# Twenty fp32 projection groups and two latent projections turned into three-product fp32r groups

**Trace summary.** How to read it: one execution, slowest core, us unless ns; L and a number is a source line. 1 busy time by engine, 2 the same in 40 slices (tenths; PEclk the granted TensorE clock), 3 DMA queues, 4 the chain that set the end, 5 groups by cost and what they waited for, 6 DMA issues and landing times.

```text
span 753.5 us, 9245 instructions
## 1 busy us (share of the span) xinstructions
PE 687.4 (91%) x3308; PEld 408.9 (54%) x3308; DVE 453.6 (60%) x907; ACT 261.6 (35%) x490; POOL 109.0 (14%) x82
## 2 busy tenths in 40 slices
PE   2799999999899969999999897899999999999993
PEld 0355664445555536878998675544454445433531
DVE  0364227888666466545307755459877767775577
ACT  0501148886455433334323253122122212221111
POOL 2330001000000094304464600000000000000000
PEclk9899999999999976999999898899999999999997
DMA  9993377576000600030336407999999999999962
GB/s 339 366 296 117 113 260 249 204 276 251 4 0 1 223 0 2 1 112 1 113 136 230 165 1 270 341 396 393 394 396 395 393 392 393 395 396 394 393 239 84
DMA packets 77163, 171.84 MB, mean 228 GB/s; under 512 B 3032, under 2 KB 5696, under 8 KB 77120
## 3 DMA queue, kind: packets, MB, share of 16 engines
q1 hardware_dynamic: 74496, 167.52, 60.3%
q0 software_dynamic: 688, 1.57, 1.0%
q10 hardware_dynamic: 1936, 2.18, 0.8%
HBM read 169.53 MB, written 1.73 MB: 227 GB/s over the span
## 4 chain that ended last, share of the span: by engine, by line
PE 40%; DVE 6%; DMA 3%; issue 2%; ACT 1%; POOL 1%; DVEq 0%; SPq 0%; ACTq 0%
PE bank L1622 13%; PE bank L1663 7%; PE bank L1372 3%; DVE mem L887 3%; PE bank L1374 3%; PE bank L1373 3%; PE bank L1554 3%; DMA mem<-in_exp_w 2%; PE bank L1595 2%; POOL ring_r L607 1%; DMA mem<-in_w_o_mla 1%; PE bank L1583 1%; PE bank L1653 1%; PE bank L1636 1%; ACT mem L836 1%
## 5 line engine op out<-in xcount | busy, mean ns | idle before, releaser
L887 DVE TENSOR_TENSOR mem<-mem 128x512 f32<-128x512 f32 (+12 forms) x281 | 160.0, 583 | 42.3 <-ACT mem L711 15.5
L1426 PE MATMUL bank<-mem 128*128 128x384 f32 x384 | 127.6, 488 | 2.9 <-DVE mem L887 2.9
L1622 PE MATMUL bank<-mem 128*64 128x512 f32 x272 | 121.9, 600 | 1.9 <-DMA mem<-in_exp_w 1.1
L1623 PE MATMUL bank<-mem 128*64 128x512 f32 x272 | 121.9, 600 | 0.0
L1426 PEld LDWEIGHTS bank<-mem 128*128 128x128 f32 x384 | 71.6, 190 | 56.6 <-issue 6.7
L887 DVE TENSOR_TENSOR mem<-bank,mem 128x512 f32<-128x512 f32 (+1 forms) x110 | 71.9, 678 | 25.5 <-PE bank L1374 10.8
L607 POOL TENSOR_TENSOR ring_r<-mem,ring_r 128x1024 fp32r<-128x1024 f32 x28 | 68.7, 2480 | 82.4 <-ACT ring_r L671 82.1
L1622 PEld LDWEIGHTS bank<-mem 128*64 128x64 f32 x272 | 37.2, 138 | 79.9 <-issue 76.2
L1663 PE MATMUL bank<-mem 128*64 128x512 f32 x272 | 62.1, 598 | 1.5 <-ACT mem L846 1.5
L856 ACT ACTIVATE ye<-bank,mem 64x512 fp32r<-64x512 f32 x34 | 23.2, 682 | 66.2 <-PE bank L1663 65.8
L887 DVE TENSOR_TENSOR mem<-mem,bank 64x512 f32<-64x512 f32 x17 | 11.8, 692 | 57.2 <-ACT mem L836 57.1
(11 more groups left out here) (232 smaller groups left out, 1121.6 us busy)
## 6 DMA issues: line engine op xcount, KB each, us to landing
mem<-in_exp_w SPq DMA_DIRECT2D x102, 1024.0 KB, 14.1
mem<-in_w_mod SPq DMA_DIRECT2D x12, 2048.0 KB, 8.5
mem<-in_w_in SPq DMA_DIRECT2D x8, 2048.0 KB, 7.7
mem<-in_w_o_rnn SPq DMA_DIRECT2D x2, 2048.0 KB, 10.2
mem<-in_w_out SPq DMA_DIRECT2D x2, 2048.0 KB, 9.4
mem<-in_x_sample SPq DMA_DIRECT2D x2, 1024.0 KB, 9.4
mem<-in_w_o_mla SPq DMA_DIRECT2D x1, 2048.0 KB, 7.5
mem<-in_w_in SPq DMA_DIRECT2D x1, 1536.0 KB, 26.4
```

The source lines that it names most:

```text
L887: return dve.tensor_tensor(out, a, b, op, **kw)
L1426: mm = pe.matmul(b[:, 0:NTOK], w[:, f, P * (which % 4):P * (which % 4) + P], hT[:, f, :], start=(f == 0), stop=(f == KT - 1))
L1622: pe.matmul(banks[0][0:T, :], xk[:, f, :], w1[b][:, f, :], start=(f == 0), stop=(f == KT - 1))
L1623: mm = pe.matmul(banks[0][T:2 * T, :], xk[:, f, :], w3[b][:, f, :], start=(f == 0), stop=(f == KT - 1))
```

**Timings so far.**

| what | value |
|---|---|
| time, median of 3 (lowest to highest) | 760.65 us (757.78 to 761.59) |
| the profiled execution's own time, and its span | 755.51 us, 753.5 us |
| granted TensorE clock, mean of the span | 0.959 |
| TensorE busy | 687.4 us (91%) |
| VectorE busy | 453.6 us (60%) |
| ScalarE busy | 261.6 us (35%) |
| GpSimd busy | 109.0 us (14%) |
| ScalarE copy of 128 x 1024 into a high part, mean | 1.05 us (24 of them) |
| GpSimd subtraction of 128 x 1024 into a low part, mean | 2.48 us (28 of them) |

**Task.**

```python
def token_mixer(h, rnn_h0, ctx_ckv, ctx_krope, rope, lw):
    proj = h @ lw['w_in']      # (384 tokens, 1024) @ (1024, 4768)
    x_rnn, g_rnn, q_lat, kv_lat, k_rope, gate_logits = jnp.split(proj, list(SPLITS), axis=-1)
    y_rnn, h_final = rglru_branch(x_rnn, g_rnn, rnn_h0, lw)   # conv, gates, scan both ways, * gelu(g_rnn)
    q = (rms_norm(q_lat, lw['q_a_norm']) @ lw['w_uq'])...
    ckv = rms_norm(kv_lat, lw['kv_a_norm'])
    ...
    y_att = block_attention(q, k, v)
    gates = jax.nn.sigmoid(gate_logits).reshape(bsz, t_len, N_BRANCHES, D_MODEL)
    merged = gates[:, :, 0] * (y_rnn @ lw['w_o_rnn']) + gates[:, :, 1] * (y_att @ lw['w_o_mla'])
    return merged @ lw['w_out'], h_final, ckv, k_rope
```

**Modification.** Twelve groups (x_rnn 4 to 7 and all of g_rnn) and the eight merge gates 0 to 7, and the two latent projections, are computed as hi*hi + hi*lo + lo*hi in fp32r instead of one fp32 product. The high part of a weight group (a rounding copy into one of two buffers) is made by ScalarE for the twelve and the latents, and by GpSimd for the eight gates; the low part is written over the weights in the ring, by VectorE for the twelve and the latents, and by GpSimd for the gates. The high and low parts of hT are made ahead of x_rnn 0 by ScalarE and VectorE instead of late in attention. x_rnn 0 to 3 stay fp32. The recurrence's weights are packed in half the room, and their loads, and those of eight small rows, move from GpSimd's queue to SyncE's, ahead of the chunk of gates 0 to 3. The softplus columns are computed earlier on VectorE, and the first g_rnn chunk is loaded earlier.

```diff
+GROUPS = {"xrnn": range(4, 8), "gate": range(8), "grnn": range(8)}
+GROUP_BESIDE = {("xrnn", 2): ("xrnn", 4), ("xrnn", 3): ("xrnn", 5), ("xrnn", 4): ("xrnn", 6), ("xrnn", 5): ("xrnn", 7),
+                ("qlT", 0): ("grnn", 0), ("ckvT", 0): ("grnn", 1)}
+GROUP_BESIDE.update({("grnn", g - 2): ("grnn", g) for g in range(2, 8)})
...
-        lruw = view(at_kl, 32, P)
+        lruw = view(at_kl, 16, P)
...
-        hT_hi, hT_lo = blocks_r("hT_hi", at_q, KT), blocks_r("hT_lo", at_hT, KT)
+        hT_hi, hT_lo = blocks_r("hT_hi", at_hi, KT), blocks_r("hT_lo", at_hT, KT)
+        ring_g = [[rounded(f"ring_g{b}_{h}", ring_at[b] + SLOT // 2 * h, KT // 2, 512) for h in range(2)] for b in range(RING)]
+        group_hi = {kind: [rounded(f"{kind}_hi{b}", at + KT * P * b, KT, P) for b in range(2)]
+                    for kind, at in (("xrnn", at_q + 4096), ("gate", at_kl + 16 * P), ("grnn", at_bc))}
+        lat_hi = {"qlat": rounded("qlat_hi", at_q + 6144, KT, QL), "kvlat": rounded("kvlat_hi", at_y, KT, CK)}
+        lat_lo = {kind: [rounded(f"{kind}_lo{q}", ring_at[b] + 2 * n * q, 2, n) for q in range(KT // 2)]
+                  for kind, b, n in (("qlat", 2, QL), ("kvlat", 3, CK))}
...
+        def group_parts(kind, j):
+
+            slot, cols = slot_of((kind, j // 4)), slice(P * (j % 4), P * (j % 4) + P)
+            lows = [ring_g[slot][h][:, :, cols] for h in range(2)]
+            return view(ring_at[slot], KT, 512)[:, :, cols], group_hi[kind][j % 2], lows
+
+        def group_high_part(engine, kind, j):
+
+            raw, hi, _ = group_parts(kind, j)
+            slot = slot_of((kind, j // 4))
+            engine.wait_ge(loaded[slot], 16 * loads(chunk_no[(kind, j // 4)]))
+            if j - 2 in GROUPS[kind]:
+                engine.wait_ge(filled, done(kind, j - 2))
+            elif kind == "grnn":
+                engine.wait_ge(filled, done("lru", (15, 1)))
+            return raw, hi
+
+        def group_low_part(engine, kind, j):
+
+            raw, hi, lows = group_parts(kind, j)
+            n = GROUPS[kind].index(j)
+            engine.wait_ge(group_high[kind], n + 1)
+            for h in range(2):
+                f4 = slice(4 * h, 4 * h + 4)
+                engine.tensor_tensor(lows[h], raw[:, f4, :], hi[:, f4, :].bitcast(F32), ALU.subtract).then_inc(group_low[kind], 1)
...
+                if (kind, c) == ("gate", 0):
+                    lv = lruw.rearrange("p (j k) m -> p j k m", k=2)
+                    for d in range(2):
+                        for s, name in enumerate(("lru_wa", "lru_wx")):
+                            src = io[name][0, d].rearrange("(j h) k m -> h k j m", h=2)
+                            for hh in range(2):
+                                rows = 64 * (hh if s == 0 else 1 - hh)
+                                sp.dma_start(lv[rows:rows + 64, :, d, 64 * hh:64 * hh + 64], src[hh]).then_inc(lruw_in, 16)
...
+            def exchange(j):
+
                 pool.wait_ge(conv_done, j + 1)
                 if j >= SWAPS:
                     pool.wait_ge(filled, done("lru", (2 * (j - SWAPS) + 1, 1)))
-                for lo, hi in ((0, 64), (64, 128)):
+                for n, (lo, hi) in enumerate(((0, 64), (64, 128))):
                     pool.tensor_copy(xswap[lo:hi, j % SWAPS, :], xc[128 - hi:128 - lo, j, :]).then_inc(swapped, 1)
+                    pool.wait_ge(swapped, 2 * j + n + 1)
+
+            def group_split(j):
+
+                raw, hi = group_high_part(pool, "gate", j)
+                pool.tensor_copy(hi, raw).then_inc(group_high["gate"], 1)
+                group_low_part(pool, "gate", j)
+
+            for j in range(SWAPS):
+                exchange(j)
+            group_split(0)
+            for j in range(SWAPS, KT):
+                group_split(j - 3)
+                pool.wait_ge(group_low["gate"], 2 * (j - 3) + 2)
+                exchange(j)
+            for j in range(KT - 3, KT):
+                group_split(j)
...
+                    if f == KT - 1:
+                        for q in range(KT // 2):
+                            act.wait_ge(hT_ready["dve"], q + 1)
+                            act.wait_ge(*out_of("hT", 2 * q))
+                            act.wait_ge(hT_ready["act"], q + 1)
+                            act.wait_ge(*out_of("hT", 2 * q + 1))
+                            act.activation(hT_hi[q], hT[:, 2 * q:2 * q + 2, :], ACT.Copy).then_inc(hThi_ready, 1)
+                if kind != "grnn" and (kind, which) in GROUP_BESIDE:
+                    other = GROUP_BESIDE[(kind, which)]
+                    raw, hi = group_high_part(act, *other)
+                    act.activation(hi, raw, ACT.Copy).then_inc(group_high[other[0]], 1)
+                if kind == "xrnn" and which >= 5 and which < 7:
+                    lat = ("qlat", "kvlat")[which - 5]
+                    act.wait_ge(loaded[slot_of((lat, 0))], 16 * loads(chunk_no[(lat, 0)]))
+                    for q in range(4):
+                        f2 = slice(2 * q, 2 * q + 2)
+                        act.activation(lat_hi[lat][:, f2, :], chunk_ap((lat, 0))[:, f2, :], ACT.Copy).then_inc(lat_high, 1)
...
+                    if (kind, which) in GROUP_BESIDE:
+                        other = GROUP_BESIDE[(kind, which)]
+                        raw, hi = group_high_part(act, *other)
+                        act.activation(hi, raw, ACT.Copy).then_inc(group_high["grnn"], 1)
...
+                if kind == "xrnn" and which in (6, 7):
+                    w = which - 6
+                    lat = ("qlat", "kvlat")[w]
+                    for q in range(4):
+                        f2 = slice(2 * q, 2 * q + 2)
+                        dve.wait_ge(lat_high, 4 * w + q + 1)
+                        tt(lat_lo[lat][q], chunk_ap((lat, 0))[:, f2, :], lat_hi[lat][:, f2, :].bitcast(F32), ALU.subtract).then_inc(lat_low, 1)
+                if kind != "grnn" and (kind, which) in GROUP_BESIDE:
+                    group_low_part(dve, *GROUP_BESIDE[(kind, which)])
...
+                        softplus_cols()
...
-                        softplus_cols()
+                        for q in range(KT // 2):
+                            dve.wait_ge(hThi_ready, q + 1)
+                            tt(hT_lo[q], hT[:, 2 * q:2 * q + 2, :], hT_hi[q].bitcast(F32), ALU.subtract).then_inc(hTlo_ready, 1)
...
-                elif kind == "ornn" or (kind == "gate" and which >= 8) or kind == "omla":
+                elif kind in GROUPS and which in GROUPS[kind]:
+                    g = GROUPS[kind].index(which)
+                    if kind == "xrnn" and g == 0:
+                        pe.wait_ge(hTlo_ready, KT // 2)
+                    slot, cols = slot_of((kind, which // 4)), slice(P * (which % 4), P * (which % 4) + P)
+                    for f in range(KT):
+                        if f % 4 == 0:
+                            pe.wait_ge(group_low[kind], 2 * g + f // 4 + 1)
+                        mm = split_product(b[:, 0:NTOK], [group_hi[kind][which % 2][:, f, :], ring_g[slot][f // 4][:, f % 4, cols]],
+                                           [part[f // 2][:, f % 2, :] for part in (hT_hi, hT_lo)], f == 0, f == KT - 1)
+                elif kind == "ornn" or kind == "gate" or kind == "omla":
...
-                    w = weights((kind, 0))
                     width = QL if kind == "qlat" else CK
                     for f in range(KT):
-                        mm = pe.matmul(b[:, 0:width], hT[:, f, which * P:which * P + P], w[:, f, :], start=(f == 0), stop=(f == KT - 1))
+                        pe.wait_ge(lat_low, (4 if kind == "kvlat" else 0) + f // 2 + 1)
+                        mm = split_product(b[:, 0:width], [part[f // 2][:, f % 2, which * P:which * P + P] for part in (hT_hi, hT_lo)],
+                                           [lat_hi[kind][:, f, :], lat_lo[kind][f // 2][:, f % 2, :]], f == 0, f == KT - 1)
```

More of the change, by code:

```diff
@@ L36 @@
 BASE = 16512
+SCRATCH = 1024
 SLOT = 4096
@@ L57, in stream_plan @@
     plan += [("xrnn", 0), ("xrnn", 1), ("qlat", 0), ("kvlat", 0)]
-    plan += [("gate", 0)] + [("mod", c) for c in range(4, 9)] + [("gate", 1)] + [("mod", c) for c in range(9, 12)]
-    plan += [("uq", 0), ("ukv", 0), ("grnn", 0), ("grnn", 1)]
+    plan += [("gate", 0)] + [("mod", c) for c in range(4, 9)] + [("gate", 1), ("grnn", 0)] + [("mod", c) for c in range(9, 12)]
+    plan += [("uq", 0), ("ukv", 0), ("grnn", 1)]
     plan += [("ornn", 0), ("ornn", 1), ("gate", 2), ("gate", 3), ("omla", 0)]
@@ L120, in split_plan @@
     plan += spread(("gate", 2), [("ornn", b) for b in (4, 4, 5, 5)])
-    plan += spread("hT", [("ornn", b) for b in (6, 6, 7, 7)]) + spread("yatt", [("gate", 8), ("gate", 8), ("gate", 9), ("gate", 9)])
+    plan += spread("yatt", [("gate", 8), ("gate", 8), ("gate", 9), ("gate", 9)])
     plan += spread(("gate", 3), [("gate", b) for b in range(8, 12)]) + spread(("omla", 0), [("gate", b) for b in range(12, 16)])
@@ L124, in split_plan @@
     return plan
```

(55 more changed lines are left out.)

**Outcome.** Change in run time: -0.49%.

With the change the kernel takes 754.82 us in the median (749.19 to 759.92), beside 758.04 us before in the same measurement: a ratio of 0.9951, 95% interval 0.9929 to 0.9974. It is faster by half a per cent; 15 us had been forecast.

The account below looks back on a forecast made before the run. TensorE was taken to bound x_rnn, the latents and g_rnn, and VectorE the recurrence. Savings of 8.2 us before the recurrence, 1 in it and 7.1 in g_rnn, less 1.2, made 15 us: 745.5 us, range 737 to 757.

Parts of the forecast that it names:

- the recurrence would begin 8 us earlier: Stretch before the recurrence: four x_rnn groups save 3.6 us and the latents 4.6 us, with TensorE setting the time.
- VectorE bounds the recurrence: Recurrence: VectorE, busy 25.97 of 30 us, ends it, so the gain from quicker gates mostly vanishes.
- quick gates were to relieve TensorE of 7.1 us: Recurrence: eight gates at 0.89 us less each give TensorE 7.1 us, which VectorE and ScalarE cannot follow.
- the recurrence would still win 1 us: Recurrence: 1 us counted as won, with GpSimd making about 3.6 us of parts per gate.
- a slowdown of VectorE beside GpSimd: Recurrence: a VectorE operation of 384 columns took 1.27 us beside a busy GpSimd, one of 386 otherwise 0.56.
- The forecast's way to the other side: Recurrence: GpSimd doubles VectorE's operations for 3 of 3.6 us per gate, adding 20 us; about 766 us; slower had chance 0.07.
- eight g_rnn groups save 7.1 us: g_rnn, behind the recurrence: TensorE is full again and VectorE has room, so eight groups save 7.1 us.
- 1.2 us for the first low part: Between the recurrence's end and g_rnn 0: making the first low part costs about 1.2 us.

**Why the prediction was wrong.**

The main cause of the measured outcome: the splitting of the eight merge gates on GpSimd delays VectorE, which bounds the recurrence, so that the recurrence grew from 87.19 to 99.74 us and ate most of what the rest of the change had won. With that splitting left out and the gates as eight fp32 products again (of the input's high part alone), the recurrence took 87.25 us and the kernel 739.44 us instead of 754.82. With the splitting kept and the gates at that pace of fp32 the recurrence took 99.88 us; with the gates as three products and no splitting, 87.53 us. So the loss goes with the splitting and not with TensorE's pace.

- That the recurrence would begin 8 us earlier was right: it began at 95.54 us instead of 104.51, 9.0 earlier. An fp32 group had been priced at 5.18 us and a three-product group at 4.29; the four rewritten x_rnn groups took 16.94 us (56.45 to 73.39), 4.24 each, and the parts found room on VectorE and ScalarE while TensorE never waited.
- That VectorE bounds the recurrence, so that quicker gates bring little there, was right, more than was said: without the splitting the stage took 87.53 us with quick gates and 87.25 with slow ones, although quick gates were to relieve TensorE of 7.1 us.
- That the recurrence would still win 1 us, the splitting included, is the step that failed: it lost 12.55 us. The forecast named a slowdown of VectorE beside GpSimd, 1.27 us for an operation where 0.56 is usual, but its sum charges nothing for it and gives no reason. VectorE was busy 14.7 us longer (79.98 us for 65.28); the six splits that fell into the stage cost it 14.7 / 6 = 2.45 us each. Its idle time hid little of that: it was 21.9 us before and 19.8 after, so 2.2 of the 14.7 us vanished there. Most of that idle time is waiting for ScalarE (before the change 15.5 us, in ten waits for one line's activations), in the steps between two batches; the finishing of a batch runs without a gap, and a split beside it delays everything behind.
- The price itself was read off unlike operations: 1.27 us is the mean of seven operations on one tensor (TENSOR_SCALAR), two of which took 0.42 us with GpSimd idle, and 0.56 us is an operation on two tensors. The like comparison was there: before the change, a two-tensor operation of 384 columns took 0.56 us alone (at 255.82 us), and five in a row from 261.85 us, nearly all beside GpSimd's splitting, took 5.83 us.
- The forecast's way to the other side had GpSimd hold VectorE up and the recurrence grow by 8 x 2.5 = 20 us: the right mechanism, left out of the likeliest case. It counted eight splits where six fell into the stage (two ran before it, beside the latents), and hid nothing in idle time. That its 2.5 us came near the measured 2.45 is luck: operations that take twice as long for 3 us lose 1.5 us, not 2.5.
- That eight g_rnn groups save 7.1 us, less 1.2 us for the first low part, was right within 2 us: that stage took 61.12 us instead of 68.99, and the gap ahead of it grew by 0.7 us.

The Trainium skill, "SBUF — State Buffer", Who interferes with whom, states that a VectorE instruction with two SBUF inputs contends with a GpSimd instruction that reads SBUF. This case's trace agrees: beside a GpSimd split the two-input operations took 1.29 and 1.52 us instead of 0.56, and two of the scans 2.17 instead of 1.21. By the Trainium skill, "SBUF — State Buffer", Summary: rules for kernel authors, the second of the two to issue blocks fully until the first has finished. The trace agrees here too: in the recurrence, three VectorE operations of 386 columns began during a GpSimd cast, 0.17, 0.41 and 0.60 us into it, and each ended 0.41 or 0.42 us behind the cast's end; the rows in the last section show it.

By the Trainium skill, "SBUF — State Buffer", Who interferes with whom, a VectorE instruction with at most one SBUF input, outside the two-port modes, doesn't contend with GpSimd. The trace agrees: a reduction from PSUM beside a GpSimd copy took 0.18 us, as it did elsewhere.

What stays open: the changed kernel's runs spread from 749.19 to 759.92 us, and only one execution was profiled, so what separates its span's 5.4 us of gain from the median's 3.2 us is not shown. The granted clock goes with it: the profiled execution had 0.959, the highest of the 14, the four quickest had 0.950 to 0.959 and the other ten 0.944 to 0.953; whether the clock is the cause no run shows. Nor is it shown how much of the recurrence's loss passes through TensorE's lower clock there, or where the 1.8 us come from that the stages behind g_rnn took less.

**What to carry to other kernels.**

An idle engine is not a free one: before work is given to GpSimd, look at what VectorE does at that time, and if it bounds the stage with operations on two SBUF tensors, count the added time. It can exceed the work that was taken off VectorE: here a split on GpSimd cost VectorE 2.45 us, while with the splitting moved to ScalarE and VectorE it paid 8.0 / 6 = 1.3 us a split, and the kernel took 748.88 us instead of 754.82. Idle time of a bounding engine is slack only if the new work falls into it; see in the timeline whether it lies where the new work will run. Where one change acts in several stages, ask of each whether the engine that is relieved bounds it: here the same rewriting won 9 and 8 us where TensorE was full, and nothing where it was not.

**What the runs showed of the hardware.**

VectorE and GpSimd held each other up for whole instructions, and the one that began second waited. The timelines of both engines after show it:

```profile
103.45 1.04 POOL L636 CAST gate_hi<-mem 128x1024 fp32r<-128x1024 f32 x1 [5.09 <-PE bank L1462]
103.86 1.04 DVE L961 TENSOR_TENSOR mem<-mem 128x386 f32<-128x386 f32 x1 [1.27 <-ACT mem L781]
...
146.49 1.46 POOL L636 CAST gate_hi<-mem 128x1024 fp32r<-128x1024 f32 x1 [5.18 <-PE bank L1462]
146.49 0.56 DVE L969 SCALAR_TENSOR_TENSOR mem<-mem 128x386 f32<-128x386 f32 x1
147.09 1.28 DVE L961 TENSOR_TENSOR mem<-mem 128x386 f32<-128x386 f32 x1
```

The operation at 103.86 us ended 0.41 us behind the cast that was under way, the one at 147.09 us 0.42 us behind its cast, and the one at 163.24 us (1.29 us, beside a cast from 163.07 to 164.11 us) 0.42 us as well; alone each takes 0.56. The one that began together with a cast, at 146.49 us, kept its 0.56 us, and the cast took 1.46 us instead of 1.04. So GpSimd lost too, but less: its two subtractions of a gate took 2.79 to 3.46 us in all eight splits, while a piece of VectorE's work that takes 2.33 us alone took 4.98. Operations of 8 columns were held up as well as those of 386: a pair of additions took 1.25 us beside a split and 0.64 us without.

TensorE's clock fell in the recurrence, though TensorE did not bound it: after each of its three waits for VectorE (4.40, 5.91 and 3.81 us) the 16 matmuls of an lru group took 2.90 to 2.95 us, where the other five groups took 1.53 us. The granted clock was 0.79 from 128 to 134 us, behind the first of them, a mix of both levels, 1.2 and 2.4 GHz, and 1.00 again from 134 to 139 us.
